# Splitting the low halves of key, query and value weights on VectorE instead of GpSimd, in a hybrid decoder layer on eight cores

## What was changed

The eight low halves of K_A, Q_A, V_M and V_M + 1 are written by VectorE. The key splits stand in the loop over token tiles in VectorE's program, the query splits after the fourth unit of the key and query projections, and the value splits at the end of units 1, 2, 8 and 9 of attention. GpSimd has no work left in the attention stage. ScalarE's, TensorE's and the DMA queues' programs are as they were.

```diff
@@ stage_projections, VectorE
                     if 5 <= t:
                         value_low(t - 5)
+                    if t in (NT // 2 + 3, NT // 2 + 4):
+                        k.split_low(dve, Weights.K_A, [t - NT // 2 - 3])
                 for u in range(len(units)):
                     unit(u)
+                    if u == 3:
+                        k.split_low(dve, Weights.Q_A)
                     if u >= 1:
                         unit_low(u - 1)
@@ stage_projections, GpSimd
-                    if t in (NT // 2 + 3, NT // 2 + 4):
-                        k.split_low(pool, Weights.K_A, [t - NT // 2 - 3], nc.gpsimd)
...
-                k.split_low(pool, Weights.Q_A, engine=nc.gpsimd)
@@ stage_attention, VectorE and GpSimd
                     if u + 1 < U:
                         low_part(u + 1)
+                    if u in SPLITS:
+                        k.split_low(dve, Weights.V_M + SPLITS.index(u) // 2, [SPLITS.index(u) % 2])
                 output(PAIRS - 1)
-
-            @block.gpsimd
-            def _(pool):
-                for i in range(len(SPLITS)):
-                    k.split_low(pool, Weights.V_M + i // 2, [i % 2], nc.gpsimd)
```

## What the kernel has to compute

```python
a = rms_norm(x, g_mix_pre)
z = a @ w_in
qk_pre, v_m, o_m, gates, q_a, k_a, v_a = jnp.split(z, cuts, axis=-1)
...
h_a = dilated_attention_prompt(q_a, k_a, v_a, slopes)
...
mix = jnp.concatenate([h_m, h_a.astype(x.dtype).reshape(B, T, D_A)], axis=-1) @ w_out
x = x + rms_norm(mix, g_mix_post)
hf = rms_norm(x, g_ffn_pre)
f = (jax.nn.silu(hf @ w_gate) * (hf @ w_up)) @ w_down
x = x + rms_norm(f, g_ffn_post)
```

## Where the time went without the edit

| | us |
|---|---|
| median of 3 runs | 776.97 |
| profiled execution, its own time | 776.19 |
| span of its slowest core (core 1) | 773.8 |
| spans of the other cores | 737.9 to 760.7 |

### One profiled run, no edit

One profiled execution on the slowest core, in us unless ns is written; L12 is line 12 of the kernel. 1 busy time (PEld: TensorE's weight loads), 2 busy tenths in 40 slices (PEclk: granted clock), 3 DMA queues, 4 the chain that ended last, 5 costly groups with the idle time before them and its releaser, 6 DMA issues. The chain is left out here.

```text
span 773.8 us, 12080 instructions; the slowest of 8 cores (737.9 to 773.8 us)
## 1 busy us (share of the span) xinstructions
PE 641.9 (83%) x4831; PEld 459.4 (59%) x4831; DVE 403.1 (52%) x789; ACT 278.5 (36%) x539; POOL 186.1 (24%) x207
## 2 busy tenths in 40 slices
PE   0677958887689799779767679889999999999983
PEld 0347636665476586557554469765666666666883
DVE  0663357777342514787775334648565655632213
ACT  0543136655231312343443444524333334433200
POOL 2243103110000001321322324634343434201012
PEclk9988999799699879898897579899999999999997
DMA  2942323434312312202202263006443435542002
GB/s 63 328 145 72 112 74 109 147 118 148 113 35 82 95 29 66 78 27 66 92 1 94 61 237 124 29 28 192 135 146 127 156 117 200 175 150 75 1 7 76
DMA packets 27321, 79.92 MB, mean 103 GB/s; under 512 B 5625, under 2 KB 10641, under 8 KB 26987
## 3 DMA queue, kind: packets, MB, share of 16 engines
q1 hardware_dynamic: 26571, 77.20, 30.5%
q0 software_dynamic: 672, 1.73, 0.6%
HBM read 75.53 MB, written 3.39 MB: 102 GB/s over the span
## 5 line engine op out<-in xcount | busy, mean ns | idle before, releaser
L230 PE MATMUL share_f_ps<-share_f_h_in,share_f_w_cut 128*128 128x376 bf16 (+2 forms) x384 | 119.2, 314 | 3.9 <-DVE share_f_w_cut L218 3.0
L231 PE MATMUL share_f_ps<-share_f_h_in,share_f_w_cut 128*128 128x376 bf16 (+2 forms) x384 | 119.2, 314 | 0.0
L232 PE MATMUL share_f_ps<-share_f_h_in,share_f_w_cut 128*128 128x376 bf16 (+2 forms) x384 | 119.0, 314 | 0.0
L218 DVE TENSOR_TENSOR share_f_w_cut<-share_f_w_raw,share_f_w_cut 128x1024 bf16<-128x1024 f32 (+1 forms) x58 | 80.0, 1418 | 45.7 <-ACT share_f_w_cut L210 45.6
L210 ACT ACTIVATE share_f_w_cut<-share_f_w_raw 128x1024 bf16<-128x1024 f32 (+1 forms) x60 | 65.3, 1135 | 41.2 <-PE share_f_ps L232 40.7
L218 POOL TENSOR_TENSOR share_w_cut<-share_w_raw,share_w_cut 128x1536 bf16<-128x1536 f32 (+1 forms) x20 | 52.5, 2630 | 92.5 <-ACT share_w_cut L210 92.5
L230 PE MATMUL share_f_ps<-share_f_hidden,share_f_w_cut 128*128 128x376 bf16 (+2 forms) x242 | 66.0, 284 | 0.0
L231 PE MATMUL share_f_ps<-share_f_hidden,share_f_w_cut 128*128 128x376 bf16 (+2 forms) x242 | 66.0, 284 | 0.0
L232 PE MATMUL share_f_ps<-share_f_hidden,share_f_w_cut 128*128 128x376 bf16 (+2 forms) x242 | 66.0, 284 | 0.0
L2129 POOL TENSOR_TENSOR share_f_hidden<-share_f_hf,share_f_hidden 128x376 bf16<-128x376 f32 x22 | 38.8, 1765 | 64.1 <-ACT share_f_hidden L1975 64.1
L230 PE MATMUL share_m_ps_u<-share_w_cut,share_x_hi 128*128 128x384 bf16 (+7 forms) x144 | 46.3, 322 | 9.4 <-DVE share_w_cut L218 5.1
(11 more groups left out here) (318 smaller groups left out, 1503.3 us busy)
## 6 DMA issues: line engine op xcount, KB each, us to landing
share_f_w_raw<-in_weights SPq DMA_DIRECT2D x44, 512.0 KB, 4.4
share_f_w_raw<-in_weights SPq DMA_DIRECT2D x16, 704.0 KB, 5.1
share_a_bias_then_probs<-in_share_bias SPq DMA_DIRECT2D x24, 368.0 KB, 3.1
share_w_raw<-in_weights SPq DMA_DIRECT2D x10, 768.0 KB, 5.3
share_w_raw<-in_weights SPq DMA_DIRECT2D x14, 512.0 KB, 3.7
share_w_raw<-in_weights SPq DMA_DIRECT2D x4, 640.0 KB, 5.1
share_mix<-in_share_x_turned SPq DMA_DIRECT2D x4, 512.0 KB, 9.0
share_p_x_tok_then_unit<-in_share_x_rows SPq DMA_DIRECT2D x4, 512.0 KB, 9.6
```

Source lines behind the costliest of these rows:

```text
L218: (engine or self.nc.vector).tensor_tensor(cut[:, 1, half * n:half * n + n], self.raw(p)[0][:, 0:n], cut[:, 0, half * n:half * n + n], ALU ...
L230: pe.matmul(out, w_hi, x_hi, start=first, stop=False, skip_group_check=True)
L231: pe.matmul(out, w_hi, x_lo, start=False, stop=False, skip_group_check=True)
L232: return pe.matmul(out, w_lo, x_hi, start=False, stop=last, skip_group_check=True)
```

## On the chip

New time over old: 1.0108, so slower.

The changed kernel is slower: a median of 784.84 us against 776.13 us (four executions of the kernel before; the 776.97 us above is of three), ratio 1.0108 with a 95% interval of 1.0073 to 1.0144. In its profiled execution (784.21 us) core 1 is still the slowest, 781.8 us against 773.8, but core 2 has come up to 779.3 us from 760.7. The ratio leaves out executions in which the cores of one die ran slower at a lower granted clock: one of 807.03 us, and the profiled one, whose core 1 still lies with the 780.9 to 782.3 us of the three executions that count. Lines are renumbered by one inside attention (L760 is L761, L709 is L710).

What follows compares the result with a forecast made beforehand. The prediction took a relay of engines, not one busy engine, to bound the kernel where the change acts. Attention's 8.6 us less 2.1 us gained makes 6.5 us slower on core 1: 783.5 us, range 778.5 to 788.

Steps and rivals of the forecast that it cites:

- The four delays: Value splits in attention, ahead of the next scale: 3.1, 2.4, 1.0 and 2.1 us lost, together 8.6 us.
- The other side: TensorE's queued work covers most of each attention delay; freed projections and VectorE win 2 to 4 us: 774 us.
- Attention: Core 1's attention stage: the value splits on VectorE delay the scales and add 8.6 us.
- The projections: Before attention: with the key splits off GpSimd, the projections should end about 2 us earlier.
- The predicted step: In the projections, VectorE's diagonal takes 0.27 us instead of 2.41, no longer holding back the value tile.
- The query splits: In the projections, some 3.5 us of VectorE where it is under 40% busy and TensorE holds three banks: nought.
- only core 1 was summed: The sum of 6.5 us was made on core 1, taken as the slowest by 13 us.

## Looking back

### Why the prediction was right, and where its terms were off

The prediction was slower by 6.5 us, 783.5 us; measured were 784.84 us and a ratio of 1.0108 (1.0073 to 1.0144), some 8.4 us. The direction and the mechanism held. Two terms were too small, one of them a cost and the other a gain, and the slowest core's sum comes out near the measured time partly because they offset each other.

**The main cause: where the value splits stand in VectorE's program.** In attention VectorE, TensorE and ScalarE pass each unit around in a relay (scale, transpose, copy, low part, next scale). The change puts four splits between the low part and the next scale, and a split cannot start before ScalarE has written its high half. On the slowest core VectorE waited 1.51, 1.51, 1.08 and 1.08 us for it and split for 1.76, 1.76, 1.23 and 1.23 us. With these four splits alone moved to VectorE in the kernel before, the time rose to 790.13 us, ratio 1.0158 (1.0067 to 1.0249). With them alone put back on GpSimd in the changed kernel, it fell from 784.84 to 771.79 us, ratio 0.9928 (0.9892 to 0.9963). With the splits one unit later core 1's waits were gone and the ratio was 1.0012 (0.9979 to 1.0045). In that later unit but before the low part, where VectorE had 0.56 us to spare per unit, it was 0.9995 (0.9963 to 1.0027). VectorE's work was the same in these last two and in the changed kernel, so of attention's loss most is the place and little the work: core 1's attention took 93.64 us in the changed kernel, 86.36 and 82.90 with the splits moved, and 81.32 with them on GpSimd. In the times the place accounts for less: the better of the two places brought back 6.7 of the 13.1 us between 784.84 and 771.79. That place still took 778.18 us, 6.4 more than with these splits on GpSimd, of which the traces show 1.6 us in attention; the rest was not traced.

**The four delays: right in sum.** Predicted were 3.1 us at the first split, 2.4 at the second (3.1 less 0.75 for a scale that GpSimd's split no longer holds up), 1.0 and 2.1 at the narrow ones, 8.6 in all. The scale starts in the traces before and after the change give 3.04, then 3.03 less 0.76, then 2.08 and 1.28: 8.7. The two narrow ones came the other way round: the one predicted to be half hidden behind late TensorE work cost in full, and the one behind it less, so that the sum of these two fits is luck.

**The other side, that TensorE's queued work would hide most of each delay, fell.** TensorE's wait for the scale grew from 14.6 to 20.6 us. At the first split it had done its queued scores by 120.1 us and then stood for 3.48 us, and both wide splits moved the next scale by their full 3.0 us.

**Attention was still 2.3 us too small a term: 10.9 measured against 8.6.** The rest lies in two units without a split, in which TensorE runs slower. Stretches of the two traces on core 1 (length, TensorE, weight loads, VectorE, ScalarE, GpSimd busy, granted clock, DMA share, GB/s); ahead the unit's stretch before the change, then the same unit in the changed kernel, for one unit and then for the other:

```profile
178.40:181.80 3.40, 3.02 (x33) 2.25 (x31) 2.63 (x7) 1.76 (x5) 0.00 (x0) 1.00 0.12 29
```

```profile
184.40:189.40 5.00, 5.00 (x34) 3.85 (x32) 2.77 (x7) 1.76 (x5) 0.00 (x0) 0.55 0.08 20
```

```profile
130.40:133.80 3.40, 2.90 (x32) 2.04 (x31) 2.65 (x6) 1.75 (x5) 0.47 (x1) 1.00 0.44 133
```

```profile
132.50:136.90 4.40, 4.40 (x35) 2.54 (x35) 2.72 (x7) 1.74 (x4) 0.00 (x0) 0.79 0.39 102
```

The slower stretch of the second pair (132.5 to 136.9 us) lies right behind the two wide splits; TensorE stood 3.48 us for the first of them, and from 123.5 to 126.4 us, right behind, its granted clock was 0.60. The slower stretch of the first pair (184.4 to 189.4 us) lies far from any split. Its low clock begins behind a wait of 1.83 us for VectorE; the kernel before has the same wait (1.84 us) and no low clock behind it, and with the value splits on GpSimd the same unit took 3.79 us. So the runs do not show the splits to be its cause. The clock by itself as the main cause is ruled out by the moved splits, which took most of attention's loss away without touching TensorE's work. The Trainium skill ("TensorE: Matmul & The Clock Gate", section "What's actually happening") says that the array is throttled by default and activity releases the throttle; the 0.60 right behind the 3.48 us in which TensorE stood agrees.

**The projections: 2 us predicted, 3.0 to 3.8 measured on core 1.** The predicted step was that VectorE's diagonal would no longer be held up beside GpSimd's pair of key splits, and it was right: the diagonal fell from 2.41 to 0.29 us, the store behind it was issued at 56.13 instead of 58.15 us, and TensorE's last wait fell from 3.31 to 0.95 us. In the kernel before with only the value splits moved, where the key splits are GpSimd's, the diagonal took 2.87 us and ended 0.08 us behind GpSimd's pair. Counted from the first value product, attention's first scale comes 3.0 us earlier in the changed kernel, and 3.6, 3.7 and 3.8 us earlier in the three other kernels whose key and query splits are VectorE's; with the value splits alone moved it comes 0.2 us earlier. The Trainium skill ("SBUF — State Buffer", section "Who interferes with whom") names `tensor_scalar` among the VectorE operations that can take a port pair shared with GpSimd, and says that whichever starts second is blocked until the first is done. The diagonal is such an operation, and its end at GpSimd's end agrees. What the gain has beyond TensorE's shorter wait was not traced to one row, and no run moved the key splits without the query splits. The query splits were predicted to cost nought, and no cost shows: from the first key product to the first score of attention it is 41.2 us before and 40.9 after.

**The step that failed: only core 1 was summed.** The prediction called core 1 the slowest by 13 us and left the others out. Core 2's attention grew by 20.9 us, twice core 1's, in the changed kernel, and by 20.7 with the value splits alone moved, and in the profiled execution core 2 ended within 2.5 us of core 1. Its VectorE waits up to 5.24 us for a high half, because ScalarE first copies far scores that TensorE still has to make. Its granted clock from 129 us to the end of attention (210 us before, 232 after) fell from 0.93 to 0.79. In the three executions behind the ratio core 2 took 773.6, 778.7 and 783.3 us, and in the last of them it was the slowest core, ahead of core 1's 782.3. In the others core 1 set the time, so the number hardly suffered from this omission, which is luck.

**What stays open.** With the value splits on GpSimd and the key and query splits on VectorE the time fell by 0.7%, about 5.6 us. In that kernel's trace core 1's span fell by 4.5 us: it began its first value product 1.9 us earlier than before the change, where the programs are alike; from there to attention it gained 3.6 us, which is the projections' share; its attention, the same program as before the change, took 1.4 us less; and what lies behind attention took 2.5 us more. So less than the whole gain is the mechanism, and how much of the rest is chance the runs do not settle. The mLSTM stage of core 1, from its first product to the first of the feed-forward part, took 247 to 256 us in the six traces with the same instructions.

### What to carry to other kernels

Work moved onto an engine with idle time is priced by the place in that engine's program, not by its share of busy time: look at what the next instruction there releases, and at whether the moved work's input is ready when the engine arrives. Here four splits made core 1's attention 93.64 us long where they stood ahead of an operation on the relay and before their input was ready, 82.90 us one unit later in a spot with slack, and 81.32 us on the engine that they came from. The fastest kernel measured (771.79 us) left them there and moved only the key and query splits. When cores run different shares, work out the sum for each core that could become the slowest, since the one with the most waiting in front of the moved work need not be the one that is slowest today.

### What the runs showed of the hardware

GpSimd took 3.10 us for a split of 1536 columns that VectorE did in 1.75 us, and 2.13 us for one of 1024 columns against 1.22. While GpSimd ran one, a VectorE operation from SBUF to SBUF that takes 0.60 us alone took 1.36 us, so taking those splits off GpSimd also gives VectorE time back. Two VectorE subtractions of SBUF inputs beside GpSimd's query splits took 1.22 and 1.98 us before the change, and 0.28 and 0.40 us after it. The eight splits are 12.9 us of work on VectorE, but its busy time grew by only 8.2 us. Not expected was how far the same instructions spread from trace to trace: 247 to 256 us for the mLSTM stage of core 1. The granted clock of its 25 us stretches lay between 0.50 and 1.00.
